# Last expert's up and down chunks in halves, and half a subtraction moved behind the rows' low part, in a hybrid decoder block

**Profiler page.** One profiled execution on the slowest core, in us unless ns is written; L12 is line 12 of the kernel. 1 busy time (PEld: TensorE's weight loads), 2 busy tenths in 40 slices (PEclk: granted clock), 3 DMA queues, 4 the chain that ended last, 5 costly groups with the idle time before them and its releaser, 6 DMA issues.

```text
span 1159.1 us, 15851 instructions
## 1 busy us (share of the span) xinstructions
PE 1077.4 (93%) x6742; PEld 508.8 (44%) x6742; DVE 305.9 (26%) x594; ACT 183.2 (16%) x348; POOL 12.1 (1%) x35
## 2 busy tenths in 40 slices
PE   8999999999998888888899999998889988879897
PEld 6998885433333333333333333333333333333336
DVE  5998673411111111111111111111111111111137
ACT  6544212101000000000001111100000000000024
POOL 2000000000000000000000000000000000000000
PEclk9999999999999999999999999999999999999999
DMA  9845483999999999999999999999999999999990
GB/s 300 266 135 217 155 338 148 377 425 429 428 426 429 429 427 430 428 428 429 427 426 430 425 428 428 425 430 425 428 428 428 429 428 428 430 426 427 426 379 38
DMA packets 52834, 439.92 MB, mean 380 GB/s; under 512 B 5019, under 2 KB 23987, under 8 KB 27572
## 3 DMA queue, kind: packets, MB, share of 16 engines
q1 hardware_dynamic: 52500, 438.19, 91.1%
q10 hardware_dynamic: 288, 1.05, 0.3%
HBM read 438.17 MB, written 1.05 MB: 379 GB/s over the span
## 4 chain that ended last, share of the span: by engine, by line
PE 51%; DMA 45%; issue 1%; ACT 1%; DVE 1%; SPq 0%; POOLq 0%; POOL 0%; DVEq 0%
DMA ring_low<-in_w_up 42%; PE bank L341 21%; PE bank L689 9%; PE bank L362 7%; PE bank L791 2%; PE bank L815 2%; PE bank L372 2%; DMA ring_low<-in_w_ple_gate 2%; PE bank L308 2%; DMA ring_low<-in_w_in 1%; PE bank L992 1%; PE bank L721 1%; PE bank L850 1%; ACT wide L430 1%; PE bank L349 1%
## 5 line engine op out<-in xcount | busy, mean ns | idle before, releaser
L341 PE MATMUL bank<-ring_low,wide 128*64 128x512 f32 x2000 | 449.5, 595 | 46.2 <-DMA ring_low<-in_w_up 42.9
L341 PEld LDWEIGHTS bank<-ring_low,wide 128*64 128x64 f32 x2000 | 137.7, 136 | 336.7 <-issue 237.3
L362 PE MATMUL bank<-ring_high,wide 128*64 128x512 f32 x1024 | 226.8, 595 | 21.3 <-ACT wide L430 21.3
L407 DVE TENSOR_SCALAR wide<-bank 128x512 f32<-128x512 f32 x32 | 22.1, 691 | 456.0 <-PE bank L341 456.0
L362 PEld LDWEIGHTS bank<-ring_high,wide 128*64 128x64 f32 x1024 | 70.7, 137 | 155.9 <-issue 127.6
L689 PE MATMUL bank<-x_parts_r,w_parts_r 128*128 128x256 f32 x480 | 87.7, 285 | 0.2 <-DVE ring_parts L120 0.2
L411 DVE TENSOR_SCALAR wide<-bank 128x512 f32<-128x512 f32 x32 | 22.1, 691 | 221.3 <-PE bank L341 221.3
L689 PEld LDWEIGHTS bank<-x_parts_r,w_parts_r 128*128 128x128 f32 x480 | 74.7, 192 | 2.0 <-issue 2.0
L689 PE MATMUL bank<-x_parts_r,ring_parts 128*128 128x256 f32 x240 | 67.9, 283 | 0.0
L424 ACT ACTIVATE wide<-bank 128x256 f32<-128x256 bf16 x32 | 12.2, 382 | 349.3 <-PE bank L318 349.3
L372 PE MATMUL bank<-wide 64*128 64x512 f32 x256 | 63.9, 616 | 0.1
(11 more groups left out here) (241 smaller groups left out, 662.6 us busy)
## 6 DMA issues: line engine op xcount, KB each, us to landing
ring_high<-in_w_down SPq DMA_DIRECT2D x64, 2048.0 KB, 21.8
ring_low<-in_w_up SPq DMA_DIRECT2D x64, 2048.0 KB, 25.6
ring_low<-in_w_gate SPq DMA_DIRECT2D x61, 2048.0 KB, 24.4
ring_low<-in_w_in SPq DMA_DIRECT2D x18, 1024.0 KB, 8.9
wide<-in_w_o SPq DMA_DIRECT2D x2, 2048.0 KB, 10.6
ring_low<-in_w_ple_gate SPq DMA_DIRECT2D x4, 1024.0 KB, 25.3
ring_low<-in_w_attn_out SPq DMA_DIRECT2D x1, 2048.0 KB, 8.0
ring_low<-in_w_conv_out SPq DMA_DIRECT2D x1, 2048.0 KB, 7.8
```

Source lines behind the costliest of these rows:

```text
L341: last = nc.tensor.matmul(dst[n * 64:(n + 1) * 64, :], xT[:, GROUP * c + kk, :], at[:, col + n * HALF:col + (n + 1) * HALF], start=False, ...
L362: last = nc.tensor.matmul(bank_y[n * 64:(n + 1) * 64, :], hT[:, k % 4, (k // 4) * 64:(k // 4 + 1) * 64], ring_slot(slot)[:, kk * D + n * H ...
L407: nc.vector.tensor_scalar(g_clip, bank_g[:, :], SWIGLU_LIMIT, None, ALU.min).then_inc(s["gclip_ready"], 1)
```

**Old kernel.**

- time, median of 3 runs: 1161.41 us (1160.24 to 1162.04)
- profiled execution: own time / span: 1160.83 us / 1159.1 us
- granted TensorE clock, mean: 0.997 of full speed
- TensorE busy: 1077.4 us (93%)
- VectorE / ScalarE busy: 305.9 us (26%) / 183.2 us (16%)
- moved by DMA: 439.92 MB, mean 380 GB/s
- chain that ended last: TensorE 51%, DMA 45%

**Reference program.**

```python
def reference(x, p, ...):
    h = x
    for i in range(DEPTH):                                   # DEPTH = 1
        ...                                                  # attention and convolution branches
        h = h + merged @ w_o[i]
        h = h + moe_ffn(rmsnorm(h, norm_ffn[i]), w_router[i], b_router[i], w_gate[i], b_gate[i],
                        w_up[i], b_up[i], w_down[i], b_down[i])
        pg = jax.nn.sigmoid(rmsnorm(h, norm_ple[i]) @ w_ple_gate[i])
        h = h + pg * (p[i] @ w_ple_proj[i])
    return rmsnorm(h, norm_final)

def expert_block(args):                                      # one expert, its rows
    xb, e = args
    g = jnp.minimum(xb @ w_gate[e] + b_gate[e], SWIGLU_LIMIT)
    u = jnp.clip(xb @ w_up[e] + b_up[e], -SWIGLU_LIMIT, SWIGLU_LIMIT)
    return ((u + 1.0) * g * jax.nn.sigmoid(SWIGLU_ALPHA * g)) @ w_down[e] + b_down[e]
```

**Modification.** The last expert's chunks are loaded by a loop of their own. Its second up chunk and both down chunks (slots 3, 4 and 5) come as two transfers of 1 MB each, the first of which signals a semaphore of its own, and TensorE waits for each half. On VectorE, the second half of the first gate part's subtraction moves from ahead of the addition of the experts' sum to behind the first low part of the rows; the second low part of the rows moves ahead of the second gate part's subtraction.

```diff
--- before.py
+++ after.py
@@ -135,9 +135,9 @@
                 return [(slice(0, 2 * D), c + 2)]
             return [(slice(0, D), 1), (slice(D, 2 * D), 2)]
 
-        def gate_low(dve, c):
-
-            for cols, count in gate_steps(c):
+        def gate_low(dve, c, steps=slice(None)):
+
+            for cols, count in gate_steps(c)[steps]:
                 dve.wait_ge(s["pg_high"], count)
                 nc.vector.tensor_tensor(gate_part(c, 1)[:, cols], ring_low[:, c, cols], gate_part(c, 0)[:, cols],
                                         ALU.subtract).then_inc(s["pg_low"], 1)
@@ -263,6 +263,7 @@
         x_dma = [sem(f"x_dma{t}") for t in range(NT)]
         ao_dma, co_dma, kept_dma = sem("ao_dma"), sem("co_dma"), sem("kept_dma")
         chunk_dma = [sem(f"chunk_dma{n}") for n in range(RING)]
+        half_dma = {c: sem(f"half_dma{c}") for c in range(RING // 2, RING)}
         pgate_dma = [sem(f"pgate_dma{n}") for n in range(PLE_CHUNKS)]
 
         names = """pg_high pg_low x_high x_low w_high w_low consts gains_turned gains_ready params_turned params_ready sumsq mean_sq rstd normed x_turned hnT_ready
@@ -319,7 +320,14 @@
                                         gates3[:, t, e, :], start=t == 0, stop=t == NT - 1)
             last.then_inc(s["gathered"], 1)
 
-        def pe_expand(pe, i, b, which, kept=(), before=0):
+        def landed(pe, slot, count, kk, halves):
+
+            if halves and slot in half_dma and kk == 0:
+                pe.wait_ge(half_dma[slot], 16)
+            else:
+                pe.wait_ge(chunk_dma[slot], count)
+
+        def pe_expand(pe, i, b, which, kept=(), before=0, halves=False):
 
 
             dst = bank_u if which else bank_g
@@ -334,8 +342,10 @@
                 if GROUP * c in place:
                     pe.wait_ge(kept_dma, 16 * sum(len(pieces) for pieces in kept_gate.values()))
                 else:
-                    pe.wait_ge(chunk_dma[slot], (i + 1 - missed(before, slot)) * 16)
+                    landed(pe, slot, (i + 1 - missed(before, slot)) * 16, 0, halves)
                 for kk in range(GROUP):
+                    if halves and kk == GROUP // 2:
+                        landed(pe, slot, (i + 1 - missed(before, slot)) * 16, kk, halves)
                     at, col = place.get(GROUP * c + kk, (ring_slot(slot), kk * D))
                     for n in range(2):
                         last = nc.tensor.matmul(dst[n * 64:(n + 1) * 64, :], xT[:, GROUP * c + kk, :],
@@ -349,14 +359,16 @@
                 last = nc.tensor.transpose(bank_u[:, j * P:(j + 1) * P], h_act[:, features(j)], ident[:])
             last.then_inc(s["turned"], 1)
 
-        def pe_down(pe, i, prepared):
+        def pe_down(pe, i, prepared, halves=False):
             pe.wait_ge(s["hT_ready"], i + 1)
             pe.wait_ge(s["selT_ready"], prepared)
             pe.wait_ge(s["gslot_ready"], prepared)
             for c in range(PER_MAT):
                 slot = 2 * PER_MAT + c
-                pe.wait_ge(chunk_dma[slot], (i + 1) * 16)
+                landed(pe, slot, (i + 1) * 16, 0, halves)
                 for kk in range(GROUP):
+                    if halves and kk == GROUP // 2:
+                        landed(pe, slot, (i + 1) * 16, kk, halves)
                     k = GROUP * c + kk
                     for n in range(2):
                         last = nc.tensor.matmul(bank_y[n * 64:(n + 1) * 64, :],
@@ -554,8 +566,18 @@
                 load_chunks(sp, i, i, kept_chunks.get(i, 0))
                 if i == MID + 2:
                     sp.dma_start(w_proj_sb, w_ple_proj[0].rearrange("(k p) n -> p k n", p=P)).then_inc(proj_dma, 16)
-            with sp.Fori(PLE_AT + 1, E) as i:
+            with sp.Fori(PLE_AT + 1, E - 1) as i:
                 load_chunks(sp, i, i)
+            for c in range(RING):
+                sp.wait_ge(s["chunk_used"], (E - 2) * RING + (c + 1))
+                rows = mats[c // PER_MAT][0, E - 1, (c % PER_MAT) * ROWS:(c % PER_MAT + 1) * ROWS, :]
+                if c in half_dma:
+                    for half, done in enumerate((half_dma[c], chunk_dma[c])):
+                        tiles = slice(half * GROUP // 2, (half + 1) * GROUP // 2)
+                        sp.dma_start(ring_slot(c).rearrange("p (k n) -> p k n", n=D)[:, tiles, :],
+                                     rows.rearrange("(p k) n -> p k n", p=P)[:, tiles, :]).then_inc(done, 16)
+                else:
+                    sp.dma_start(ring_slot(c), rows.rearrange("(p k) n -> p (k n)", p=P)).then_inc(chunk_dma[c], 16)
             finish_passes(sp, lambda i, e, chunk: load_chunks(sp, i, e), lambda: None, lambda: None,
                           lambda: sp.wait_ge(s["chunk_used"], E * CHUNKS * RING))
             rows = D // PLE_CHUNKS
@@ -960,11 +982,11 @@
             def last_one():
                 i, b = E - 1, 1
                 pe_expand(pe, i, b, 0, before=E)
-                pe_expand(pe, i, b, 1)
+                pe_expand(pe, i, b, 1, halves=True)
                 pe_combine_tile(pe, i - 1, 0, 0)
                 pe_turn(pe, i)
                 pe_combine_tile(pe, i - 1, 0, 1).then_inc(s["combined"], 1)
-                pe_down(pe, i, E)
+                pe_down(pe, i, E, True)
                 pe_stay_warm(3)
                 pe_combine_tile(pe, i, b, 0).then_inc(s["tile_combined"], 1)
                 pe_combine_tile(pe, i, b, 1).then_inc(s["combined"], 1)
@@ -1618,13 +1640,14 @@
                                         ALU.subtract).then_inc(s["x_low"], 1)
 
             def tail():
-                gate_low(dve, 0)
+                gate_low(dve, 0, slice(0, 1))
                 add_experts(0, "tile_combined", 1)
                 take_turned(0, g_ple, 9)
                 take_turned(1, g_ple, 10)
                 rows_low(0)
+                gate_low(dve, 0, slice(1, 2))
+                rows_low(1)
                 gate_low(dve, 1)
-                rows_low(1)
                 add_experts(1, "combined", E)
                 gate_low(dve, 2)
                 gate_low(dve, 3)
```

**Forecast.** The gate product, stalled on VectorE's low product, was taken to hold the end; ScalarE's wait for the first gate part absorbs the halves' gain. 0 - 0 + 0.9 us on 1161.4 us: 1162.2 us, between 1160.3 and 1163.7 us.

**Effect.** The kernel needs nearly the same time, 0.19% more.

The kernel after takes 1163.58 us (median, 1161.68 to 1165.45), the kernel before 1160.73 us on the same chips. The ratio of their times is 1.0019, with a 95% interval of 1.0013 to 1.0026: 2.2 us slower (1.5 to 3.0 us). The middle of the interval, 0.19%, lies just within 0.2%, its upper end does not. The lowest times differ by 1.69 us, the medians by 2.85 us.

What follows compares the result with a forecast made beforehand.

Steps and rivals of the forecast that it cites:

- the sum: Whole kernel: 0 - 0 + 0.9 us on 1161.4 us, giving 1162.2 us, no change by the bound.
- this step: Gate product: TensorE wants the second part's low product at 1132.05 us, ready at 1132.98 us; stall about 0.9 us.
- Their step: Last expert: 1.24 us wait for up chunk goes, but output eviction stays behind ScalarE's gate part; gain 0.
- VectorE freed early: Ahead of the experts' addition: moved subtraction (1.18 us) frees VectorE, gains nothing since the add waits for the output.
- The step that failed: Last expert's down product: ends near 1121.9 instead of 1123.2 us; its 1.2 us gain ends in ScalarE's wait, counted 0.
- the unused 1.2 us: Last expert's down product: gain from the removed up chunk wait, ending in ScalarE's wait for the gate part.
- way to slower: DMA queue: 768 additional, smaller packets delay the gate part by about a microsecond, stall grows, 1164.0 us; slower chance 0.12.

**Why the range held and the sum was too small.**

The forecast was 1162.2 us, no change by 0.2%, between 1160.3 and 1163.7 us. Measured were 1163.58 us and 2.2 us of loss by the ratio, where 0.9 us had been forecast. That the range held is in part luck. It was laid around 1161.4 us, the median of three executions of the kernel before, whose median of 21 is 1160.73 us; laid around that, it would have ended near 1163.0 us, below the measured time. And the 0.19% of the ratio lie just inside the bound of 0.2%.

**The largest part of the loss, 0.9 of 2.2 us, is VectorE's new order.** Between the rows' first low part and the second gate part's low product now stand the half of the subtraction (1.14 us) and the rows' second low part (0.60 us). TensorE wants that product after 12 matmuls of the gate product and now stands still: with the two moves on VectorE alone, the last 96 matmuls of the gate product started 0.90 us later (7.43 instead of 6.53 us behind its start); the ratio of its times, 1.0008, says 0.9 us too, with an interval that includes none (0.9999 to 1.0017). Everything behind waits for TensorE, so it reaches the end. The forecast had this step, the wait and its 0.9 us right, both moved operations included.

**The halves move the work forward, and it buys nothing.** Their step was that TensorE's 1.24 us of waiting for the second up chunk go away and the down product ends earlier, but that ScalarE does not evict it before the first gate part has landed and its high part is done. The down product ended 17.44 us behind the start of the last up chunks' product instead of 18.89 us, 1.45 us earlier; the eviction began 1.91 us behind the landing, where it had been 1.92 us. All of that comes from the up chunk: the 32 matmuls of the down product took 7.09 us with whole chunks and with halves. With the eviction put ahead of the high part, it began 0.04 us after the down product's end, and the gate product started 0.4 us earlier than before, counted from the same chunks. This step was right, and the order on ScalarE is what it said.

**VectorE freed early gains nothing.** Right: with the two moves on VectorE alone it waited 1.49 us ahead of the addition instead of 0.36 us.

**The step that failed is that the earlier end of the down product costs nothing.** The forecast took the unused 1.2 us as a zero. They became idle time of TensorE, 1.81 us of it ahead of the last combine, and in the profiled execution its granted clock fell to 0.50 behind it (1.2 instead of 2.4 GHz). The combine took 3.52 us instead of 1.99, and the gate product started 1.45 us later, counted from the landing of the gate part. Another 0.16 us go with the fall: with VectorE's new order the last 96 matmuls started 7.59 and 7.60 us behind the start of the gate product in the two traces with the fall, and 7.43 and 7.44 us behind it in the two without that keep ScalarE's order. The fall does not come in every execution: with the halves alone the same idle time of 1.82 us left the clock at 1.00 and cost nothing; without the three matmuls on constants, at 2.58 us of idle time, it was there again and cost 1.42 us up to the gate product, but the kernel took no longer than the kernel after.

How much of the 2.2 us it makes is an estimate. The parts that are there with and without a fall are 0.90 + 0.22 + 0.36 = 1.48 us (the last two follow below), which leaves 0.7 us for it. The groups of times agree: the lowest groups of the two kernels, 1160.65 and 1162.11 us, are 1.46 us apart, and in the kernel after 8 of 21 executions lie one step of 1.4 to 1.6 us above that and 5 lie two steps above, where before 5 of 21 lay one step above. Why the steps are more frequent in the kernel after is not shown. The idle time is the one change seen ahead of the fall, but the kernel with the halves alone has it too and showed no more steps than the kernel before. This cause stays open.

**A term that was not in the sum is the cost of the halves themselves, 0.6 us.** With the halves alone the first gate part landed 0.23 us later behind the last up chunks' product, and the end of the span lay 0.38 us farther behind the last part of the gate product (0.22 and 0.36 us in the kernel after). With the last expert's chunks in a loop of their own but whole, both were as before (17.14 and 23.41 us), so they belong to the transfers in two, or to their three semaphores. The forecast's way to slower had named the packets, with 768 more and a microsecond; there were 384 more of data and 48 small ones, and 0.2 us.

The profiled execution shows 4.5 us between the spans. Of these 1.41 us lie ahead of the last up chunks, with a granted clock of 0.91 in the first 20 us, which came and went between executions of several kernels. It is no part of the explanation.

**What to carry to other kernels.**

A wait that is removed on one engine is worth only as much as the next consumer takes at once: look at what its instruction stands behind on its own engine, here a conversion that waits for a transfer. If nobody takes it, count the new idle time of TensorE as a risk for its clock, and not as zero. An operation moved out of one engine's way is moved into another's: before moving it, work out when each product behind the new place is wanted, and move no second one ahead of it without need. And where a sum is smaller than the spread of the times, take the time before from more than three executions.

**What the runs showed of the hardware.**

- Idle times of TensorE of 1.8 us were followed by a granted clock of 0.50 in one trace (1.81 us, the kernel after) and by 1.00 in another (1.82 us, the halves alone), at the same place in the program; the fall lasted for about 3 us and cost 1.4 us up to the next product.
- A packet of 16 KB on the queue that carries instructions took 1.06 us on one DMA engine. Where it came ahead of the landing of a transfer of 1 MB, that landing was 1.2 us later (23.6 instead of 22.3 us from its issue), while the landing of the next one was unchanged. The earlier fetch came with seven more matmuls in TensorE's program.
- Three transfers of 2 MB as six of 1 MB came with 0.2 us of delay of what was queued behind them, while the DMA engines moved about 428 GB/s.
- The three more semaphores, or the transfers that use them, came with about 0.37 us more between the last issue and the end of the span.
